# Sliding attention with the values as the stationary operand and a transposed output

### Which function is being tuned?

```python
p = softmax_with_sink(jnp.concatenate([s_lat, s_ctx], axis=-1), sk).astype(v.dtype)
return (jnp.einsum('bkgqs,bskd->bqkgd', p[..., :3 * ATTN_BLOCK], vb)
        + jnp.einsum('bkgqc,bckd->bqkgd', p[..., 3 * ATTN_BLOCK:], vc))
...
y = (g[..., 0, :] * (from_heads(oa_) @ w_a) + ...
```

### What was edited?

The product is turned round: the values are the stationary operand, with 64 output rows for each group (group 0 on output partitions 0 to 63, group 1 on 64 to 127), and the transposed probabilities of two heads at once are the moving operand, 256 columns. The output is then already transposed, so it is written straight into `aqT` and the transposes at the end of each tile, their wait and their store are gone. A reciprocal belongs to a query, which is now a column: ScalarE copies the four reciprocals of each row out to 64 columns, four small products with the identity turn them into rows, ScalarE stores these, and one VectorE operation a unit multiplies. The order of the rows of `w_a` follows the new order of heads.

```diff
--- before.py
+++ after.py
@@ -732,11 +732,12 @@
     with ExitStack() as st, nc.Block() as block:
         SS = e.sb(st, f"a_probs{l}", [P, 2, 4, NTOK])
         PT = e.sb(st, f"a_probsT{l}", [P, 4, 4, P])
-        O = e.sb(st, f"a_out{l}", [P, 8, DH])
+        IB = e.sb(st, f"a_inv_cols{l}", [P, 4, DH])
+        IR = e.sb(st, f"a_inv_rows{l}", [P, 2, P])
         stats = e.sb(st, f"a_stats{l}", [P, 2, 6, 4])
-        s_sc, s_cp, s_m, s_ex, s_tr, s_pt, s_pv, s_o, s_ot, s_oev = (sem(f"{n}{l}") for n in (
+        s_sc, s_cp, s_m, s_ex, s_tr, s_pt, s_pv, s_o, s_iv, s_ib, s_ir, s_irs = (sem(f"{n}{l}") for n in (
             "a_scores", "a_scores_stored", "a_max", "a_exp", "a_transposed", "a_probsT_ready", "a_pv", "a_out_ready",
-            "a_outT", "a_outT_stored"))
+            "a_inv", "a_inv_cols_ready", "a_inv_rows_done", "a_inv_rows_stored"))
 
         MAX, NEGMAX, SINKED, SUM, INV, ESINK = range(6)
 
@@ -774,8 +775,6 @@
                 pe.wait_ge(s_ex, u + 1)
                 if u >= 1:
                     pe.wait_ge(s_o, u)
-                if u >= 2:
-                    pe.wait_ge(s_oev, u // 2)
                 for h in range(4):
                     if h == 3 and 1 <= u <= fills:
                         e.fill.wait_cols(pe)
@@ -783,20 +782,19 @@
                         last = T.transpose(PS[:, 4 + h, k * P:k * P + P], SS[:, u % 2, h, k * P:k * P + P], e.ident)
                 last.then_inc(s_tr, 1)
                 pe.wait_ge(s_pt, 2 * u + 2)
-                for h in range(4):
-                    for k in range(n // P):
-                        last = T.matmul(PS[:, 4, h * DH:h * DH + DH], PT[:, h, k, :],
-                                        m.misc[:, k, (h // 2) * DH:(h // 2) * DH + DH], start=k == 0, stop=k == n // P - 1)
+                pe.wait_ge(s_ib, u + 1)
+                for i in range(2):
+                    for g in range(2):
+                        last = T.matmul(PS[g * DH:g * DH + DH, 5, i * P:i * P + P], IB[:, 2 * g + i], e.ident,
+                                        start=True, stop=True)
+                last.then_inc(s_ir, 1)
+                for k in range(n // P):
+                    for g in range(2):
+                        last = T.matmul(PS[g * DH:g * DH + DH, 4, 0:2 * P], m.misc[:, k, g * DH:g * DH + DH],
+                                        PT[:, 2 * g:2 * g + 2, k, :], start=k == 0, stop=k == n // P - 1)
                 last.then_inc(s_pv, 1)
                 if u < fills:
                     e.fill.products(pe, 7)
-                if jj == 1:
-                    i = u // 2
-                    pe.wait_ge(s_o, u + 1)
-                    for j in range(4):
-                        last = T.transpose(PS[:, 5, j * P:j * P + P],
-                                           O[:].rearrange("p h d -> p (h d)")[:, j * P:j * P + P], e.ident)
-                    last.then_inc(s_ot, 1)
             if fills == len(units):
                 e.fill.transpose(pe, 7)
 
@@ -835,22 +833,16 @@
                     scaled(u + 1)
                 dve.wait_ge(s_ex, u + 1)
                 e.vlink(V.tensor_tensor(mx[:, INV], mx[:, SUM], mx[:, ESINK], ALU.add))
-                e.vlink(V.reciprocal(mx[:, INV], mx[:, INV]))
+                V.reciprocal(mx[:, INV], mx[:, INV]).then_inc(s_iv, 1)
                 dve.wait_ge(s_tr, u + 1)
                 V.tensor_copy(PT[:, 0:2, 0:n // P].rearrange("p h k q -> p h (k q)"),
                               PS[:, 4:6, 0:n]).then_inc(s_pt, 1)
                 if u + 1 < len(units):
                     maxima(u + 1)
                 dve.wait_ge(s_pv, u + 1)
-                for g in range(2):
-                    last = V.tensor_tensor(O[:, 4 * g + 2 * jj:4 * g + 2 * jj + 2],
-                                           PS[:, 4, 2 * g * DH:2 * (g + 1) * DH].rearrange("p (h d) -> p h d", h=2),
-                                           e.bc(mx[:, INV, 2 * g:2 * g + 2].unsqueeze(2), P, 2, DH), ALU.mult)
-                last.then_inc(s_o, 1)
-                if jj == 1:
-                    dve.wait_ge(s_ot, u // 2 + 1)
-                    V.tensor_copy(m.aqT[:, :, t * P:t * P + P],
-                                  PS[:, 5, :].rearrange("p (j q) -> p j q", j=4)).then_inc(s_oev, 1)
+                dve.wait_ge(s_irs, u + 1)
+                V.tensor_tensor(m.aqT[:, 2 * jj:2 * jj + 2, t * P:t * P + P],
+                                PS[:, 4, 0:2 * P].rearrange("p (i q) -> p i q", i=2), IR[:], ALU.mult).then_inc(s_o, 1)
                 if u < fills:
                     e.fill.add_bias(dve, 7)
 
@@ -870,9 +862,13 @@
             for u, (t, jj) in enumerate(units):
                 if 1 <= u <= fills:
                     e.fill.store_cols(act, 7, on_act=True)
+                act.wait_ge(s_iv, u + 1)
+                A.activation(IB[:], e.bc(stats[:, u % 2, INV].unsqueeze(2), P, 4, DH), ACT.Copy).then_inc(s_ib, 1)
                 act.wait_ge(s_tr, u + 1)
                 A.activation(PT[:, 2:4, 0:nk(t) // P].rearrange("p h k q -> p h (k q)"), PS[:, 6:8, 0:nk(t)],
                              ACT.Copy).then_inc(s_pt, 1)
+                act.wait_ge(s_ir, u + 1)
+                A.activation(IR[:].rearrange("p i q -> p (i q)"), PS[:, 5, 0:2 * P], ACT.Copy).then_inc(s_irs, 1)
                 if u + 1 < len(units):
                     exps(u + 1)
             if fills == len(units):
@@ -2987,7 +2983,8 @@
             j, b = divmod(i, 3)
             gc = o[11] + b * D + j * 512
             dst[:, :KT * 512] = pack(w_in[l][:, gc:gc + 512])
-            dst[:, KT * 512:] = pack(np.asarray((w_a, w_b, w_c)[b])[l][:, j * 512:j * 512 + 512])
+            w = np.asarray((w_a, w_b, w_c)[b])[l]
+            dst[:, KT * 512:] = pack((w[aq] if b == 0 else w)[:, j * 512:j * 512 + 512])
         elif kind == "out":
             dst[:, :KT * 512] = pack(np.asarray(w_out)[l][:, i * 512:i * 512 + 512])
         else:
```

### Where does the old version spend its time?

The page is one execution under the profiler, slowest core; times in us unless marked ns, Lnnn a source line. Parts: engine busy times, 40 slices in busy tenths (PEclk is TensorE's granted clock), DMA queues, the critical chain, the costliest instruction groups (busy, mean ns, idle before and its releaser), DMA issues. The chain is left out here.

```text
span 2698.8 us, 33037 instructions
## 1 busy us (share of the span) xinstructions
PE 2248.0 (83%) x12252; PEld 1368.6 (51%) x12252; DVE 1005.1 (37%) x2084; ACT 635.1 (24%) x1310; POOL 161.5 (6%) x157
## 2 busy tenths in 40 slices
PE   4999886779998799988898519987689799888885
PEld 3887544568876444333333118865467543333332
DVE  3312555763343532111111285135665523222223
ACT  2322334232223111111111014224254311111111
POOL 0000000000000111111111230000000010000000
PEclk7999887889999899999999859988789899999997
DMA  6113453226723279999999562220034679999995
GB/s 244 63 48 125 157 219 144 76 93 235 271 102 137 101 285 405 420 420 415 417 412 410 230 259 94 79 78 1 1 115 177 246 286 404 419 420 419 419 419 214
DMA packets 95777, 639.74 MB, mean 237 GB/s; under 512 B 15168, under 2 KB 15168, under 8 KB 38656
## 3 DMA queue, kind: packets, MB, share of 16 engines
q1 hardware_dynamic: 74160, 578.85, 53.4%
q0 software_dynamic: 21456, 58.75, 5.8%
HBM read 606.57 MB, written 50.36 MB: 243 GB/s over the span
## 5 line engine op out<-in xcount | busy, mean ns | idle before, releaser
L2152 PE MATMUL banks<-weights,gatheredT 128*32 128x512 f32 (+2 forms) x1544 | 295.1, 596 | 33.7 <-DMA weights<-in_wexp 32.2
L2461 PE MATMUL banks<-weights,gatheredT 128*32 128x512 f32 (+1 forms) x1136 | 202.9, 656 | 47.4 <-DMA weights<-in_wexp 42.1
L352 PE MATMUL banks<-weights_r,hT_high 128*128 128x512 f32 (+1 forms) x592 | 229.4, 387 | 0.0
L2152 PEld LDWEIGHTS banks<-weights,gatheredT 128*32 128x32 f32 (+2 forms) x1544 | 102.3, 126 | 215.2 <-issue 211.7
L2177 PE MATMUL banks<-weights,actT 128*32 128x512 f32 (+2 forms) x688 | 150.4, 598 | 8.9 <-DMA more_weights<-in_wexp 4.7
L2461 PEld LDWEIGHTS banks<-weights,gatheredT 128*32 128x32 f32 (+1 forms) x1136 | 59.1, 126 | 170.4 <-issue 170.4
L350 PE MATMUL banks<-hT_high,weights_high_in 128*128 128x512 f32 (+1 forms) x336 | 127.3, 379 | 14.9 <-DVE weights_r L379 14.9
L2268 DVE COPY actT<-banks 128x256 f32<-128x256 f32 x44 | 18.7, 424 | 317.5 <-PE banks L2162 317.5
L379 DVE TENSOR_TENSOR weights_r<-weights,weights_high_in 128x512 fp32r<-128x512 f32 (+1 forms) x128 | 79.6, 658 | 135.4 <-ACT weights_high_in L372 135.4
L352 PEld LDWEIGHTS banks<-weights_r,hT_high 128*128 128x128 f32 x592 | 113.6, 192 | 21.8
L352 PE MATMUL banks<-hT_high,weights_r 128*128 128x512 f32 (+1 forms) x336 | 122.9, 366 | 0.0
(11 more groups left out here) (486 smaller groups left out, 4135.0 us busy)
## 6 DMA issues: line engine op xcount, KB each, us to landing
weights<-in_wexp SPq DMA_DIRECT2D x308, 1024.0 KB, 26.9
weights<-in_wseq SPq DMA_DIRECT2D x44, 2048.0 KB
more_weights<-in_wexp SPq DMA_DIRECT2D x52, 1024.0 KB, 27.3
weights<-in_wseq SPq DMA_DIRECT2D x14, 3072.0 KB
y_rows<-constants SPq DMA_DIRECT2D x4, 5632.0 KB, 25.4
x_resident<-in_wexp SPq DMA_DIRECT2D x12, 1024.0 KB
constants<-in_wexp SPq DMA_DIRECT2D x12, 1024.0 KB, 27.9
h_rows<-weights SPq DMA_DIRECT2D x6, 512.0 KB, 8.5
```

What stands on the lines that cost most here:

```text
L352: return T.matmul(out, *second, start=False, stop=False), T.matmul(out, *third, start=False, stop=stop)
L2152: last = T.matmul(PS[at:at + many, 2 + p, :], b.xT[:, p, 4 * c + k, at:at + many], weights(rank, c, k), start=c == k == 0, stop=c == 1 and ...
L2461: last = T.matmul(PS[at:at + many, 2 + p, :], b.xT[:, p, 4 * c + k, at:at + many], weights(rank, c, k), start=c == k == 0, stop=c == 1 and ...
```

### What were the times without the change?

| what | value |
|---|---|
| median of three runs | 2697.12 us |
| the profiled execution, its own time | 2700.61 us |
| its span in the profile | 2698.8 us |
| mean granted TensorE clock | 0.915 |
| TensorE busy, VectorE busy, ScalarE busy | 2248.0, 1005.1, 635.1 us |
| the mixer in layer 0 | about 264 to 367 us of the span |
| the mixer in layer 1 | about 1796 to 1855 us |
| granted clock: 264 to 301, 301 to 367, 1796 to 1855 us | 0.82, 0.84, 0.69 |
| DMA share in the same stretches | 0.48, 0.42, 0.08 |
| value products, the four context units | 3.68, 2.00, 2.00, 2.00 us |
| value products, the latent units of layer 0 | 5.16, 3.79, 5.12, 5.27 us |
| value products, the latent units of layer 1 | 7.09, 4.67, 4.92, 5.46 us |

### What happened to the run time?

Run time went down by 1.1%.

The changed kernel takes 2666.86 us, the median of four runs (2664.41 to 2671.6), beside 2696.06 us for the kernel before in the same series (2693.13 to 2699.43). The ratio is 0.9886, with a 95% interval from 0.9869 to 0.9904: 29 us or 1.1% faster. In a second series the same pair gave 2666.44 and 2699.75 us, ratio 0.988 (0.9862 to 0.9899), 33 us.

What follows compares the result with a forecast made beforehand. No transfer but a chain within each unit sets the pace. Latent units' products and spreading 12 us, context units 1 us, transposes 7 us, less 2 us for ScalarE's copy: about 18 us off 2697, so 2679 us, range 2670 to 2691.

Steps and rivals of the forecast that it cites:

- Where the change acts: In each unit a chain sets the pace; TensorE's saving ahead of the scores counts nearly in full, nothing later waits.
- The value products: Latent units: new products stream like the scores, 1.99 us against 3.79 us fast; 2.7 us instead of 5.2 us each.
- The spreading of the reciprocals: Four small products a unit, about as large as the four transposes of 0.66 us, some 0.95 us at mixed clock.
- The transposes: End of each of six tiles: output transposes, TensorE's wait and VectorE's store vanish, about 1.2 us a tile, 7 us.
- ScalarE's copy: Latent units: copying reciprocals makes ScalarE's store end some 0.2 us later than VectorE's, 2 us lost in all.
- The way to the other side: Halves not side by side, spreading twice 0.95 us over twelve units, copies, slower clock: near 2704 us; slower had chance 0.03.
- the mixture of fast and slow clock: Latent units: products of 5.2 us each at the mixed clock, scaled like 3.79 to 1.99, give 2.7 us.
- slower over sparser work: TensorE's granted clock might fall over the sparser work; part of the slower case near 2704 us, slower's chance 0.03.

### Why was the prediction right in direction and too small?

The forecast was 2679 us, a gain of 18 us in a range from 2670 to 2691 us. The measured time is 2666.86 us, a gain of 29 us, outside the range.

- **Where the change acts.** The forecast said that TensorE's time ahead of the scores is on the path of each unit, and that nothing later waits for a fixed time. Both hold: the two mixers became 34.8 us shorter and the span 34.9 us, and TensorE's busy time in them fell by 33.9 us.
- **The value products.** The forecast took the streaming time of equally many score columns, 1.99 us at the faster clock, against 3.79 us. They took 1.90 us at the faster clock, and 3.35 to 3.53 us in the three units of layer 1 that ran mostly at the slower. With the values at full width, so that no halves can overlap, the same products took 3.72 us. The overlap of the halves was thus the right ground, and it carries most of the worth of the changed work: without it the mixers were 14.3 us longer and the kernel 15 to 17 us slower, at a nearly equal clock.
- **The spreading of the reciprocals.** It was put at 0.95 us a unit at a mixed clock. It took 0.66 us at the faster clock and 1.12 us at the slower, 9.6 us over twelve units. Products and spreading together fell from 51.2 us to 35.3 us, 15.9 us, where the forecast had 13. Part of the 15.9 is the clock: with one spare product in TensorE's wait of each unit, in the kernel before and in the changed one alike, they fell from 40.3 us to 28.2 us, 12.1 us.
- **The transposes.** The forecast had 7 us. With them put back into the changed kernel it took 2673.1 us, 6.2 us more, with intervals that overlap; the mixers were 6.1 us longer than in one profile of the changed kernel and 9.2 us longer than in the other.
- **ScalarE's copy.** The forecast took 2 us off for it. Nothing of it is to be seen: in a latent unit of layer 0 the changed kernel takes 3.32 us from the start of the transposes to the first product behind them (305.77 to 309.09), the kernel before 3.33 us (325.54 to 328.87). In two units of layer 1 TensorE's wait there grew from 2.16 to 2.27 us, in others it shrank, and over the twelve units it sums to 16.8 us in both kernels. The term was over-sized by all of it. That the sum of 18 us fits the changed work at an equal clock is thus partly luck: 2 us too much for this copy stand against products and spreading that saved 12.1 us instead of 13, and transposes of 6.2 us instead of 7.
- **The way to the other side.** The forecast put a kernel whose halves don't run side by side near 2704 us. That is not the sum of its own terms: spreading of twice 0.95 us in twelve units (22.8 us) and 2 us for ScalarE, less 7 us for the transposes, give about 2715 us before any slower clock. The halves did run side by side. With the overlap taken away from the value products, and left in the spreading, the kernel with a spare product in each wait took 2678.5 us, beside 2679.88 us for the old form with one.
- **The step that failed.** The forecast took the mixture of fast and slow clock as it stood, scaled the new products by it, and left every other instruction at its old time. It named the clock only as a danger, slower over sparser work. The clock went the other way, from 0.84 to 0.92 and from 0.70 to 0.79, and the instructions that the change left alone (fill products, scores, transposes of the probabilities) took about 11 us less, a term that the forecast had at nothing without a reason. The forecast's 18 us are about what the changed work is worth at an equal clock; what is missing is this term.

The main cause of the measured outcome has two parts. The changed work is worth 18.2 us in the mixers and 18.7 us in the medians at a nearly equal clock, most of it from value products on two column halves at once (1.90 us instead of 3.72 us). The rest, by subtraction 10.5 us in one series (29.2 less 18.7) and 14.6 us in the other (33.3 less 18.7), is put down to TensorE's clock, which no longer falls so often; the untouched instructions alone took about 11 us less. That the clock had cost the kernel before so much is shown by a kernel that differs from it by one spare product in TensorE's wait in each unit: it took 2679.88 us beside 2698.53 us, with the clock of the mixers at 0.93 and 0.90 instead of 0.84 and 0.70.

In the kernel before the clock fell during value products of 64 columns, after a wait of 1.4 us; in a unit at the faster clock, behind the same wait, their weight loads were busy for 3.65 of the 3.79 us. The clock stayed up more in both kernels that differ from it there: the one whose wait is filled with a spare product (0.93 and 0.90 in the two mixers) and the changed one, whose products are others (0.92 and 0.79). The Trainium skill's page "TensorE: Matmul & The Clock Gate", section "A second HAM failure mode: psum-queue depth-cycling", tells of a kernel in which short idle times between groups of products make the clock go up and down between its two levels; the traces here agree, with fill products of 3.64 us and 1.92 us in neighbouring units. What keeps the clock up in the changed kernel, the fewer and narrower weight loads or the changed spacing of TensorE's work, was not separated and stays open.

### What carries over to other kernels?

Where TensorE's instructions of one shape come in two durations a factor of two apart (here 3.64 and 1.92 us), a forecast has to treat the clock as something that the change can move, and give the untouched instructions of the stretch a term and a range of their own. A kernel with such a pattern can be tested with one spare product in TensorE's wait before it is rebuilt. A product with a moving operand of 64 columns is best turned round only if its narrow stationary operand then leaves room for a second one beside it: here the turned kernel without the halves side by side took 2678.5 us and the old form 2679.88 us, both with the spare product.

### What did the runs show of the hardware that was not expected?

- Useless work made the kernel before 18.7 us faster, more than half of what the whole rebuild brought, and in the same two stretches.
- Eight products of 256 columns on alternating column halves took 1.90 us, the same eight with all of one half first 2.81 us, and with the full width 3.72 us. With the order that keeps the halves apart a part of the overlap is left: the second half starts when the first has started four of its eight instructions. In context units, with two products a half, almost all of the overlap is left (1.08 us beside 1.03 us).
- A slower form can be nearly free: with the halves in that order layer 1 took 47.94 us, its products longer at an equal clock and its granted clock 0.89, beside 47.88 us at 0.79 and 46.88 us at 0.82 in two profiles of the changed kernel.
- The granted clock varies between executions of one kernel: nine runs of the kernel before lie between 2681.43 us at a mean of 0.925 and 2702.74 us at 0.914.
